# An eight-core decoder trunk: four orders changed in its prelude (output weights, last V tiles, first block's heads, first index list)

### Which function is being tuned?

```python
q, k, v = split(x @ w_qkv, 3)              # layer 0; rotary positions on q and k
p = softmax(q k^T / 8, causal)             # 16 maps, two for each of 8 heads
a = p[:, 0] - lam * p[:, 1]
o = rms_norm(a @ v, g) * (1 - lambda_init) # each head, 128 wide
x = layer_norm(alpha * x + o @ w_o)
s1, i1 = top_k(x @ w_query . keys[0], 16)  # PEER: two half keys of 128 each
s2, i2 = top_k(x @ w_query . keys[1], 16)
top, pos = top_k(s1[:, None] + s2[None], 16)
w = softmax(top) * gelu(u_emb[eidx] . x)
x = layer_norm(alpha * x + sum(w * v_emb[eidx]))
```

### Which lines change?

Only the prelude is touched, and the counts that depend on it.

- SP waits for the last quarter of `x_stage` before it issues the rotation tables, tile 2 and the small constants. `wo` comes in four pieces of 1 MB, one behind each of the value tiles 16 to 19; `xA` and `xB` come behind tile 21.
- The last value tile of each half (19 and 23) runs by key blocks: all six products of a block, then the next block, each with its own count (`v_done`); `take_projected` copies a block as soon as it is done, and `values` waits only for the key blocks that it reads (three in block 0).
- On PE the first value tile goes ahead of `turn_exps0(0)`, and `scores(1)` behind the second. Block 0's heads are normed unit by unit, and its output product is in halves (`mix_first`), the first of them between tiles 22 and 23, into PSUM bank 2 of `cb`. So ACT loads the Sqrt table once for both units.
- ACT runs `exps(2)` behind `copy_first(0)`; PE runs `route(0)` ahead of `turn_exps0(2)` and `values(2)`.
- DVE makes the first head's list in two lists of eight (`route_first`), each with its own `idx_ready`; POOL waits for the first before gather 0 and for the second before gather 8.

```diff
             load(1)
+            sp.wait_ge(xt_loaded[3], 16)
             sp.dma_start(cos0[:], a["cos_t"]).then_inc(consts_loaded, 16)
...
-                if g == 10:
+                if V0 <= g < V0 + 4:
                     sp.wait_ge(xl_ready, C)
-                    sp.dma_start(wo[:], a["da_w_o"]).then_inc(wo0_loaded, 16)
+                    part = slice(2 * (g - V0), 2 * (g - V0) + 2)
+                    sp.dma_start(wo[:, part], a["da_w_o"][:, part]).then_inc(wo0_loaded, 16)
+                if g == V0 + 5:
                     sp.dma_start(xA[:], a["x_a"]).then_inc(x_loaded, 16)
                     sp.dma_start(xB[:], a["x_b"]).then_inc(x_loaded, 16)
...
+                pe.wait_ge(wl_ready, g + 1)
+                for kb in range(NT):
+                    product(kb, 0, False)
+                    last = product(kb, 1, True)
+                    last.then_inc(v_done, 1)
...
-                pe.wait_ge(v_out, NT * (g + 1))
+                pe.wait_ge(v_out, NT * g + L // P)
...
+            def mix_first(g):
+                pe.wait_ge(ot0_out, g + 1)
+                pe.wait_ge(et0_out, UNITS)
+                pe.wait_ge(wo0_loaded, 64)
+                mix_heads(0, range(FOUR * g, FOUR * (g + 1)), cb[:, 2, 0:2 * P])
...
+            project_values(V0)
             turn_exps0(0)
-            project_values(V0)
+            project_values(V0 + 1)
             scores(1)
-            project_values(V0 + 1)
             project_values(V0 + 2)
+            project_values(V0 + 3)
             turn_exps0(1)
-            project_values(V0 + 3)
             project_values(V0 + 4)
             values(0)
             project_values(V0 + 5)
+            turn_out(0)
             project_values(V0 + 6)
+            mix_first(0)
             project_values(V0 + 7)
             values(1)
             scores(2)
-            turn_out(0)
             turn_out(1)
-            mix(0)
+            mix_first(1)
             turn_first(0)
-            turn_exps0(2)
             first_queries(0, 0)
             first_queries(0, 1)
             turn_first_queries(0)
+            route(0)
+            turn_exps0(2)
             values(2)
-            route(0)
             scores(3)
...
+            split(20)
             copy_exps0(0)
-            split(20)
             split(21)
             exps(1)
             split(22)
-            copy_exps0(1)
             split(23)
             take_projected(0)
+            copy_exps0(1)
             take(0)
+            head_root_first(0)
+            copy_out(0)
             take_projected(1)
             take(1)
-            head_root(0)
-            copy_out(0)
+            head_root_first(1)
             copy_out(1)
             join_mix(0)
-            exps(2)
             root_first(0)
             copy_first(0)
-            copy_exps0(2)
+            exps(2)
             for quarter in range(QUARTERS):
                 repeat_tokens(0, quarter)
             join_first_queries(0)
             copy_first_queries(0)
+            route(0)
+            copy_exps0(2)
+            route_exp(0, 0)
             take(2)
-            route(0)
-            route_exp(0, 0)
             exps(3)
...
+                values, left = cand[:, 0].rearrange("p a b -> p (a b)"), rest[:, 0].rearrange("p a n -> p (a n)")
+                for eight in (slice(0, 8), slice(8, 16)):
+                    own.link(dve.max(tops[:, 0, eight], values))
+                    last = own.mark(dve.max_index(poss[:, 0, eight], tops[:, 0, eight], values))
+                    if eight.start == 0:
+                        last = own.mark(dve.match_replace(left, tops[:, 0, eight], values, -3.0e38))
+                    else:
+                        dve.tensor_tensor(shifted[:, 0], tops[:, 0], tops[:, 0, 0:1].broadcast_to([P, K]),
+                                          ALU.subtract).then_inc(exp_in, 1)
+                    own.wait(last)
...
+                    eq = cand[:, 0, eight]
+                    for half in range(2):
+                        own.link(dve.tensor_tensor(eq, rank[:, half, eight].unsqueeze(2).broadcast_to([P, 8, K]),
+                                                   iota_rank[:].unsqueeze(1).broadcast_to([P, 8, K]), ALU.is_equal))
...
+                    dve.tensor_copy(eidx[:, 0, eight], eidf[:, eight]).then_inc(idx_ready, 1)
+                    values = left
+                route(0, ROUTE_PARTS - 1)
```

More of the change, by code:

```diff
@@ L311, in sums_done, with tiles_read @@
             return QUARTERS * steps
+        def tiles_read(engine, g):
+            if g >= V0 + 3:
+                engine.wait_ge(v_done, NT * ((g - V0 + 1) // 4))
+            engine.wait_ge(tile_done, g + 1 - (g - V0 + 1) // 4 if g >= V0 else g + 1)
         @block.sync
@@ L560, in project_values, with product @@
             def project_values(g):
[L562 to L574, removed]
+                slot, at = g % SLOTS, (g - V0) % 4
+                def product(kb, half, last):
+                    c, tok, cols = 2 * at + half, slice(kb * P, (kb + 1) * P), slice(half * 512, (half + 1) * 512)
+                    pe.matmul(BANKS[kb], xh[:, c, tok], whl[:, slot, 0, cols], start=(c == 0), stop=False)
+                    pe.matmul(BANKS[kb], xh[:, c, tok], whl[:, slot, 1, cols], start=False, stop=False)
+                    return pe.matmul(BANKS[kb], xl[:, c, tok], whl[:, slot, 0, cols], start=False, stop=last)
+                if at < 3:
+                    for half in range(2):
+                        for kb in range(NT):
+                            if half == 0:
+                                tile_ready(g, kb, at == 0)
+                            last = product(kb, half, False)
+                    last.then_inc(tile_done, 1)
+                    return
+                pe.wait_ge(wl_ready, g + 1)
+                for kb in range(NT):
+                    product(kb, 0, False)
+                    last = product(kb, 1, True)
+                    last.then_inc(v_done, 1)
             def scores(s):
@@ L620, in turn_out, with mix_heads @@
                 pe.transpose(cb[:, 3, P:2 * P], o0[:, s % 2], ident[:]).then_inc(ot0_done, 1)
+            def mix_heads(b, heads, bank):
+                for c in heads:
+                    for quad, cols in zip(QUAD, QCOLS):
+                        last = pe.matmul(bank[quad], oT0[:, c], wo[:, c, cols], start=(c == 0), stop=(c == HEADS - 1))
+                        if c == HEADS - 1:
+                            last.then_inc(op0_done, 1)
+            def mix_first(g):
[3 more added lines that the diff above has]
+                mix_heads(0, range(FOUR * g, FOUR * (g + 1)), cb[:, 2, 0:2 * P])
+                if g:
+                    count["mixed"] += 1
             def mix(b):
@@ L626, in mix @@
                 count["mixed"] += 1
[L627 to L634, removed]
+                mix_heads(b, range(HEADS), cb[:, 3, 2 * P:4 * P])
             def turn_first(b):
@@ L951, in head_root, with head_root_first @@
             def head_root(b):
-                act.wait_ge(ms_ready, b + 1)
+                act.wait_ge(ms_ready, b + 2)
                 act.activation(rms[:], ss[:], ACT.Sqrt).then_inc(rms_ready, 1)
+            def head_root_first(g):
+                act.wait_ge(ms_ready, g + 1)
+                act.activation(rms[:, g:g + 1], ss[:, g:g + 1], ACT.Sqrt).then_inc(rms_ready, 1)
             def copy_out(s):
@@ L968, in join_mix @@
                 act.wait_ge(op0_done, QUARTERS * (b + 1))
-                join(part, cb[:, 3, 2 * P:]).then_inc(op0_out, 1)
+                join(part, cb[:, 3, 2 * P:] if b else cb[:, 2]).then_inc(op0_out, 1)
             def root_first(b):
@@ L1304, in head_moment, with head_moment_first, head_norm_first @@
                 dve.tensor_scalar(ss[:], ss[:], 1.0 / P, EPS, ALU.mult, ALU.add).then_inc(ms_ready, 1)
+            def head_moment_first(g):
+                dve.wait_ge(o0_out, g + 1)
+                dve.tensor_scalar(ss[:, g:g + 1], ss[:, g:g + 1], 1.0 / P, EPS, ALU.mult, ALU.add).then_inc(ms_ready, 1)
+            def head_norm_first(g):
+                dve.wait_ge(rms_ready, g + 1)
+                own.link(dve.reciprocal(rstd0[:, g:g + 1], rms[:, g:g + 1]))
+                dve.scalar_tensor_tensor(out=o0[:, g], in0=o0[:, g], scalar=rstd0[:, g:g + 1], in1=g_row[:],
+                                         op0=ALU.mult, op1=ALU.mult).then_inc(on_ready, 1)
             def head_norm(b):
-                dve.wait_ge(rms_ready, b + 1)
+                dve.wait_ge(rms_ready, b + 2)
                 own.link(dve.reciprocal(rstd0[:], rms[:]))
@@ L1456, in _ @@
             split_low(23)
-            head_moment(0)
-            head_norm(0)
+            head_moment_first(0)
+            head_norm_first(0)
+            head_moment_first(1)
+            head_norm_first(1)
             maxima(2)
@@ L1462, in _ @@
             combine(2)
-            for stage in range(ROUTE_PARTS):
-                route(0, stage)
+            route_first()
```

45 lines of the change are left out of this document (34 added, 11 removed).

### What did one profiled run look like?

The page is one execution under the profiler, slowest core; times in us unless marked ns, Lnnn a source line. Parts: engine busy times, 40 slices in busy tenths (PEclk is TensorE's granted clock), DMA queues, the critical chain, the costliest instruction groups (busy, mean ns, idle before and its releaser), DMA issues.

```text
span 1100.7 us, 13655 instructions; the slowest of 8 cores (1084.9 to 1100.7 us)
## 1 busy us (share of the span) xinstructions
PE 551.0 (50%) x4994; PEld 266.6 (24%) x4994; DVE 657.1 (60%) x1584; ACT 433.3 (39%) x1020; POOL 302.9 (28%) x263
## 2 busy tenths in 40 slices
PE   4968984254534544555424313373367535643332
PEld 3856752011211211221201100030033113310000
DVE  3727214757568688687359124785565686578344
ACT  3736215236624455436423212243333434343112
POOL 0000000233223333233313215433342333233441
PEclk9978986557665856657656655565576657665555
DMA  7474420799967999997999999999998999899994
GB/s 211 153 220 134 147 102 1 218 327 323 342 240 248 317 331 311 319 333 274 344 328 317 332 338 344 338 321 339 324 351 299 313 337 339 298 329 336 330 339 202
DMA packets 45042, 312.33 MB, mean 284 GB/s; under 512 B 5416, under 2 KB 6312, under 8 KB 11440
## 3 DMA queue, kind: packets, MB, share of 16 engines
q0 software_dynamic: 36864, 268.45, 71.7%
q1 hardware_dynamic: 8112, 43.02, 12.3%
HBM read 311.19 MB, written 0.26 MB: 283 GB/s over the span
## 4 chain that ended last, share of the span: by engine, by line
DMA 35%; DVE 25%; PE 23%; ACT 11%; issue 5%; POOL 1%; SPq 1%; DVEq 0%; POOLq 0%; ACTq 0%
DMA ring<-in_pk_uv,ew_eidx 31%; DVE ring L1253 8%; PE accA L702 6%; DMA da_w<-in_da_w 4%; PE cb L631 2%; PE accB L656 2%; ACT ew_gelu L1026 2%; ACT ew_by_token L1058 2%; ACT ew_diag L1030 1%; DVE ew_stats L1321 1%; ACT L1026 1%; ACT L927 1%; PE cb L823 1%; PE cb L588 1%; DVE da_whl L1261 1%
## 5 line engine op out<-in xcount | busy, mean ns | idle before, releaser
L518 POOL DMA_INDIRECT ring<-in_pk_uv,ew_eidx x256 | 302.1, 1180 | 776.2 <-PE accA L702 561.5
L702 PE MATMUL accA<-ring,ew_diag 128*32 128x256 f32 x2048 | 245.3, 570 | 476.9 <-ACT ew_diag L1030 476.6
L1253 DVE SCALAR_TENSOR_TENSOR ring<-ring,ew_xrep 128x1024 f32<-128x1024 f32 x256 | 310.4, 1223 | 247.0 <-DMA ring<-in_pk_uv,ew_eidx 245.0
L1026 ACT ACTIVATE ew_gelu<-sel,ew_h 128x32 f32<-128x32 f32 x256 | 81.8, 320 | 445.0 <-DVE ring L1253 444.1
L702 PEld LDWEIGHTS accA<-ring,ew_diag 128*32 128x32 f32 x2048 | 53.5, 134 | 641.5 <-ACT ew_diag L1030 591.4
L1030 ACT ACTIVATE ew_diag<-ew_gelu,ew_gates 128x32 f32<-128x32 f32 x256 | 82.3, 321 | 9.2
L1261 DVE TENSOR_TENSOR da_whl<-da_w,da_whl 128x1024 fp32r<-128x1024 f32 x24 | 29.2, 1220 | 40.4 <-ACT da_whl L901 40.4
L901 ACT ACTIVATE da_whl<-da_w 128x1024 fp32r<-128x1024 f32 x24 | 25.4, 1059 | 37.0 <-DMA da_w<-in_da_w 36.8
L1058 ACT ACTIVATE ew_by_token<-cb 32x256 f32<-32x256 f32 x48 | 18.0, 375 | 45.5 <-PE cb L631 22.8
L1026 ACT ACT_TABLE_LOAD x27 | 34.6, 1283 | 0.5
L656 PE MATMUL accB<-ew_wq,ew_xTb 128*32 128x256 f32 x384 | 32.5, 499 | 0.0
(11 more groups left out here) (212 smaller groups left out, 986.4 us busy)
## 6 DMA issues: line engine op xcount, KB each, us to landing
da_w<-in_da_w SPq DMA_DIRECT2D x24, 512.0 KB, 4.0
ew_sw_w<-in_sw_w SPq DMA_DIRECT2D x1, 5120.0 KB, 24.2
da_wo<-in_da_w_o SPq DMA_DIRECT2D x1, 4096.0 KB, 19.2
ring<-in_pk_uv,ew_eidx POOLq DMA_INDIRECT x256, 10.6
ew_wo<-in_sw_w_o SPq DMA_DIRECT2D x1, 4096.0 KB, 35.7
ew_wq<-in_pk_wq SPq DMA_DIRECT2D x1, 4096.0 KB, 41.5
ew_wq<-in_pk_wq SPq DMA_DIRECT2D x1, 3072.0 KB, 11.6
da_x_stage<-in_x_t SPq DMA_DIRECT2D x4, 512.0 KB, 9.3
```

The costliest lines, as they stand in the source:

```text
L518: pool.indirect_dma_start(out=ring[s % RING], out_offset=None, in_=a[f"pk_uv{int(m >= BLOCKS0)}"], in_offset=bass.IndirectOffsetOnAxis(ap= ...
L702: pe.matmul(accA[quad, m % 2, 0:D // QUARTERS], diag[:, s % 4], ring[s % RING][:, D:][:, cols], start=(k == 0), stop=(k == STEPS - 1)).the ...
L1026: act.activation(spread[:, s % 4], sel[:], ACT.Gelu, scale=h[:, m % 2, at]).then_inc(gelu_done, 1)
L1253: dve.scalar_tensor_tensor(out=u, in0=u, scalar=1.0, in1=xrep[:, b], op0=ALU.mult, op1=ALU.mult, accum_out=h[:, b, k:k + 1]).then_inc(dot_ ...
```

### How long did it take before?

| | |
|---|---|
| median of 3 runs | 1104.46 us (1103.93 to 1106.05) |
| profiled execution | 1102.45 us |
| its span on the slowest core (core 0) | 1100.7 us |
| spans of the other cores | 1084.9 to 1095.6 us |
| mean granted TensorE clock, core 0 | 0.646 of full speed |
| busy share of the span | PE 50%, DVE 60%, ACT 39%, POOL 28% |
| bytes moved by DMA | 312.33 MB, 284 GB/s over the span |
| first expert gather issued | 197.20 us after the span's start |

### What was expected?

The gather stage, bound by transfers, moves as a block; the prelude ahead of POOL's first expert numbers decides. 13.7 up to tile 23 plus 9.2 behind make 22.9: 1102.45 becomes 1079.5, plus 2.0 for the median, 1081.5 us; range 1072 to 1092.

### What happened to the run time?

Change in run time: -1.6%.

The changed kernel takes 1086.88 us in the median of 9 runs (1085.59 to 1088.27), beside 1104.19 for the kernel before in 10 runs: a ratio of 0.9841, 95% interval 0.9819 to 0.9863, so 15 to 20 us faster. Run again on another chip beside three experiments it gave 0.9828 (0.9793 to 0.9863). The prediction was 1081.5, range 1072 to 1092, faster: the sign holds and the time lies inside, 5.4 us above the forecast.

A forecast was written before the change was run, and what follows sets the result against it.

The forecast's parts named there:

- tile 11's wait and slow clock: Prelude, PE: the 9.5 us wait behind the 4 MB `wo` and the slow tile's 2.7 both go, 12.2 us.
- SP's wait for x: Start: tables, tile 2 and constants held until x's last quarter; 1.0 us gained, bounds -2 and +2.
- rest of the value tiles: First value tile ahead of the turn gains 1.8, insertions on PE cost 2.0, tile 19 by key blocks gains 0.7.
- tile 23 to the first gather: Prelude's last piece, before the first list: norm, half output product, table, order and list terms sum to 9.2 us gained.
- Rival B: PE's clock holds in the wait for tile 15's rotation, value tile 16 ends 2.4 to 3.2 earlier: 1077.5 us; chance 0.14.
- queries start 0.3 earlier: Tail, PE: `turn_exps0(2)` no longer stands in front of the queries, 0.3 us gained.
- half list: DVE, before the first gather: a first list of eight skips search steps and handles fewer elements, 1.9 us gained.
- 5.63 us idle: DVE's idle time ahead of the first dot product hides about 2 us more work; without it, dot up to 2 late.
- C: Loads late: `wo` pieces share the queue with tiles 17 to 19, or constants come late; 3 to 5 lost, 1085.5; 0.14.
- E: Slower: pieces hold back four value tiles and PE stays at 1.2 GHz; 34 lost against 22.9 won, 1115.5; chance 0.04.
- D: Gather stage gives back up to 17 us, from idle time that the earlier start does not move: 1098.5; chance 0.06.
- The table loads: ACT: 1.28 us each by the trace; a skill's 1.4 us drain per switch would give 1080, left out of the sum.

The follow-up runs named there:

- b1: The kernel before with only the output weights in four pieces behind tiles 16 to 19, xA and xB behind tile 21: 1098.86 against 1110.13 us.
- c0: The kernel before, unchanged, traced once more: gather stage 902.4 us, where its first trace had 898.2.
- a3: The changed kernel with 16 idle DVE products, some 20 us of delay, ahead of the first list: mean span 1100.5 us, 21.7 above the changed kernel.

### Why was the prediction right, and where it was not?

By its own steps, each as the mean of the cores where several traces show it:

| step | predicted | measured |
|---|---|---|
| tile 11's wait and slow clock | -12.2 | -11.1 (b1, last copy of V) |
| SP's wait for x | -1.0 | +1.9 (tile 4's start), +2.3 (last copy of V) |
| rest of the value tiles | -0.5 | -0.3 (end of tile 23, three traces without the wait against b1) |
| all up to the end of tile 23 | -13.7 | -10.0 (mean), -12.1 (core 0) |
| tile 23 to the first gather | -9.2 | -9.6 (mean), -10.4 (core 0) |
| first gather | -22.9 | -19.6 (mean), -22.5 (core 0) |
| gather stage | 0 | 0 (c0, a3) |

The ends of tile 23 are taken from the last copy of V, which comes 2.1 us behind it before and 0.6 after.

- **The step that failed is the start.** "x and tile 1 have the engines to themselves" was a story of shared bandwidth. The landings of x moved by 0.1 us and that of tile 1 by 0.2 to 0.5, not by 2; and tile 2, issued 7.8 us later on core 0, was ready 2.4 us later. The chain from tile 2 and the constants to tile 4 has less slack than that (the earlier trace rows had told only medians). The measured +1.9 to +2.3 lies at the upper bound, +2, and the value taken, -1.0, had the wrong sign: it was off by 3.3 at the last copy of V. With 1.1 for tile 11 and 0.2 for the value tiles, less 0.4 for the tail, the lines give a first gather 18.7 earlier; the two traces of the changed kernel show 19.6, as their last copy of V is 0.9 earlier than the mean of the six traces that share the kernel up to there. So the lines close within the scatter of 1 us between traces, no better.
- **The base was one core.** Core 0 was the slowest of the trace and also late at the first gather (197.2, mean 194.4), as its tile 11 waited 9.5 and the mean 8.5. The sum met core 0, 174.3 against 174.72, in part by luck: up to tile 23 it gave 1.6 too much and behind it 1.2 too little. The slowest core is not always the one with the late prelude, so the time gets about the mean's gain: 20.0 in the mean span on the second chip, 17.3 (15 to 20) in the time on the first. Of the 5.4 us between 1081.5 and 1086.88 the first gather explains 3.3; the other 2 belong to no step and lie inside that interval.
- **The value tiles** went as written: 9 products ahead, a stop of 2.73, 15 products at the lower clock, 32 products of `mix_first(0)` in 1.9. (Three of the eight cores stop a first time ahead of the third bank, for 0.6 to 1.0 us.) Rival B, the clock holding through the stop, did not come: 0.75 in the stop and 0.56 behind it.
- **The tail** was right in sum and wrong in terms that offset each other. In the mean of the cores, tile 23 to `copy_first` shrank by 9.4 where the terms give 8.2: the second half of the output product took 1.93 us, as PE was still at 2.4 GHz a few us behind the value tiles, 4.5 less than the 6.44 of the earlier trace rows (3.9 less in the mean), not 3.2. From there to the joins of the queries it grew by 1.5, 7.13 for 5.65 from start to start, where the terms give 1.3. But the reason is only in part the predicted one. ACT held the joins by 1.5 to 1.7 us on only three of eight cores, those with queries of 5.0 to 5.2 us; on the others the queries themselves took about 6.2 or more and would have held the joins to within 0.6 us of that without ACT's load. With the repeats moved away the joins came 1.06 earlier, and the other 0.4 are the slower queries: the step "queries start 0.3 earlier" had missed that it also costs clock. From the joins to the first gather it shrank by 1.7 where the terms give 2.35: the half list gave 1.85, and the 0.45 for `values(2)` does not show (with the whole list 14.06 us beside 13.93 before).
- **The half list** gave its 1.85 at the first issue. The cover, "5.63 us idle", was core 0's; on other cores the first gather lands in 5.7 us (2.4 to 2.7 idle on four of them), and there the two us of extra DVE work came out into the open.
- **Rivals** C and E: PE waited for no tile behind a piece of `wo` on any core. D: falls with the delay and the second trace of before. The table loads: the root now stands 0.03 us behind its moments (151.58, 151.61) where it was 0.8 behind, and `exps(2)` begins 0.02 behind its load (156.04 and 1.28, 157.34). Nothing of the 1.4 us a load that the prediction weighed beside its sum shows as idle time, so the sum by the trace's 1.28 stands.

Open remain how much of the half list reaches the end, and why equal cores spread by 20 us in the gather stage.

### What carries over to other kernels?

Look for a large load issued in front of small ones that an engine waits on: moving 4 MB behind the small tiles that PE needed sooner was about half of this gain, and it cost nothing. Make a sum like this from the mean of the cores, not from the slowest alone, and ask of each cover how long it is on the fastest core. An ordering wait in a DMA queue delays the issue of everything behind it for certain (7.8 us for tile 2 here, 2.4 at the landing); that it speeds up what is ahead has to be measured.

### What did the runs show of the hardware?

- A small PE task ahead of a product may pay for itself by the clock. Before, the turns of the block and of unit 2 stood ahead of the queries, at 1.2 GHz for 1.81 us, and the queries' 4.95 us had a mean clock of 0.75; the same 64 products had 0.70 to 0.71 after the change where they took 5.1, and 0.55 where they took 6.5. Where the joins waited for PE alone they came 5.6 us behind `copy_first` before, and 6.1 to 6.4 in the three kernels with the repeats late, though the queries start 0.3 earlier there. That the turn is the cause was not tried by itself.
- The clock did not fall as soon as the work stopped: in the 7.69 us stop behind the output product it averaged 0.85, and the product before it, after several short stops, still ran at 1.00.
- Eight cores with the same instructions issue their first gather within 3 to 8 us of each other and end 9 to 25 us apart (14 traces), and the order of the cores changes between executions of one kernel.
